# Tail columns moved into the first retention chunk, x tiles used in order of arrival, squares summed on TensorE

## The chip, the cores and the metric

One Trainium2 chip, all 8 NeuronCores, one launch of the same program on every core with different data. The metric is the device time of the slowest core in microseconds (us). Engines below: TensorE (PE; its loads of stationary values are PEld), VectorE (DVE), ScalarE (ACT), GpSimd (POOL), and SyncE (SP), which only issues DMAs here. Each takes its own instructions in program order and waits on semaphores.

## What is computed

One inference step of one hybrid layer for 1024 prompt frames and 32 sample frames (which have 512 cached frames), in fp32, D = 1024:

```python
def mixer_inputs(h, w_in, pos):
    z = jnp.einsum('btd,de->bte', h, w_in)          # h = rms_norm(x, norm1)
    q_r, k_r = rope(p[0]), rope(p[1]); v_r = p[2]; g_r = p[3]      # retention, 4 heads x 128
    q_a, k_a = rope(p[4]), rope(p[5]); v_a = p[6]                  # attention, 8 heads x 64
    q_i = rope(p[7]); k_i = rope(p[8])              # indexer: 8 query heads x 64, one key of 64 a frame
    w_i = p[9]                                      # and 8 weights a frame

def indexer_scores(qi, ki, wi):
    dots = jnp.einsum('bqhd,bld->bqhl', qi, ki) * IDX_DH ** -0.5
    return jnp.einsum('bqhl,bqh->bql', jax.nn.relu(dots), wi * IDX_HEADS ** -0.5)
# every query keeps its top 256 (sample: 136) admissible keys by these scores and attends over them;
# beside it the retention heads; then x += W_o [ret ; att]; x += W_down relu(rms_norm(x) W_up)^2; y = rms_norm(x)
```

(shortened.) The last 72 columns of W_in, the indexer's key and weights, are called the tail.

## The kernel before

**Tiles and cores.** Each core owns one prompt tile of 128 frames (T_OWN) and 4 sample frames (T_MINE); own means these 132 rows. It computes keys and values of all frames itself: the own tile, the sample's 32 rows (T_SMP) and the seven other prompt tiles 0 to 6. There is no traffic between cores. x comes in already transposed, as columns (8 blocks of 128 contraction rows).

**Weights.** W_in is cut into chunks of 256 columns, 1 MB each: Q 0 to 7 (own queries and gate), R 0 to 3 (key and value of one retention head), A 0 to 3 (keys and values of two attention heads), and the tail as a chunk of 72 columns. Then O, U and D, the output and MLP chunks. R, A, the tail and Q 2 to 7 are split: ScalarE copies the rounded high part (`split`), GpSimd or VectorE subtracts to get the low part (`low`), and a tile product (`tile_product`, L1183) is 24 fp32r matmuls, three for each of 8 contraction blocks. x tiles are split in the same way (`prep`): GpSimd multiplies by the norm gain (L1126; VectorE does it for the own columns), ScalarE copies the high part (L901), VectorE subtracts (L1622). Chunks in WHOLE (Q 0 and 1) are not split: 8 fp32 matmuls, which the profile shows as 16 (L1217). The sample's rows are 8 fp32 matmuls in four groups of the array (`sm`, L1230), copied out to `small_groups` and summed by a selection matrix (L1195).

**Row norms.** For 1/rms, x is loaded a second time as rows (`load_rows`, `x_rows` and `heads_out`), and ScalarE squares each tile with an accumulated sum into `ssq` (`rows`, L914; 128 x 1024, ten of them). VectorE and ScalarE turn groups of sums into scales (`rstd`), which are applied at the copy out of PSUM.

**Indexer.** The tail products (`tail`, L1254) compute the tail transposed: 72 rows out, 448 frames at a time, for all seven x tiles at once, so they wait for the last of them. ScalarE copies them to `tail_turned`, TensorE turns them back (`tt`), VectorE scales and ropes the keys, TensorE transposes them (`kidx`), and they are split. The 32 `dots` (L1296: 16 of 128 x 512 for the prompt, then 8 pairs of 4 x 512 and 4 x 32 for the sample) go through ScalarE's relu (L999, four buffers) and are summed on VectorE (L1684 to L1688). Then VectorE searches the threshold of the top keys (`select`, L1513 to L1590), a serial chain of some 118 us that opens with the copy L1522. The masking of the first attention scores (L1348 on TensorE, L1708 on VectorE) waits for it, and each set of scores for the masking of the one before.

**Order.** `timeline()` writes one list of items; every engine runs through it and takes its part of each item. `later(n, item)` puts an item behind the n-th next product. Three PSUM banks rotate over products, picks and turnings (`bank_ready`): a product waits until ScalarE has copied out the one three before it. DMAs are issued by SP in the order of its own code. `load_w` waits until the slot's last chunk is used, `load_cols` until the x tile four before is split (four slots). Ahead of the selection the list runs: Q 0, Q 1, R 0 own, the tail, R 0 tiles 0 to 2, then the dots with Q 2, Q 3 and R 0 tile 3 between them; behind it, under the selection, R 0 tiles 4 to 6 and the chunks A 0, R 1, Q 4, R 2.

Of the kernel before, what the change touches and what calls it, by code (L numbers as in the profile page):

```python
# [84 lines left out]
def raw_slot(c):  # L85

    if c < 3:
        return (0, 1, RAW)[c]
# [1864 lines left out]
```

## Time and profile before

| | us |
|---|---|
| median of 3 runs (lowest, highest) | 582.03 (580.87, 584.59) |
| the profiled execution | 580.73 |
| its span on the slowest core (6) | 578.8 |
| spans of all cores | 573.4 to 578.8 |
| busy: PE, PEld, DVE, ACT, POOL | 505.6, 456.0, 277.3, 222.9, 225.3 |

The span runs from the first to the last instruction of the core; what is missing to the execution's time lies around it. Busy shares are means over stages with different limits, so the rows below are read by stage. In rows of the trace the first two numbers are start and length in us from the start of the span, x24 is a count of merged instructions, and square brackets hold the idle time before and what ended it. PEclk is the granted TensorE clock as a share of full speed.

### The profile page before, as it was taken

What the parts mean: (1) busy time and instruction counts of PE and PEld (TensorE: products, weight loads), DVE (VectorE), ACT (ScalarE), POOL (GpSimd) and SP (SyncE); (2) the same over time, 40 slices, a digit from 0 to 9 for tenths busy, and PEclk for the clock granted to TensorE, in tenths of its full rate; (3) what the DMA queues carried; (4) which work ended last, traced back from release to release, by engine and by line L of the source; (5) the groups of instructions that cost most, each with busy time, mean ns of one, the idle gap of its engine ahead of it and who ended that gap; (6) DMA issues with size and microseconds to landing.
All of it is one profiled execution on the core that took longest, in us unless ns stands there. A gap on an engine that the chain in (4) does not pass through costs nothing.

```text
span 578.8 us, 10606 instructions; the slowest of 8 cores (573.4 to 578.8 us)
## 1 busy us (share of the span) xinstructions
PE 505.6 (87%) x4023; PEld 456.0 (79%) x4023; DVE 277.3 (48%) x620; ACT 222.9 (39%) x548; POOL 225.3 (39%) x391
## 2 busy tenths in 40 slices
PE   2547988689979796999989999999799999999994
PEld 2334966479969696879768969988587999999994
DVE  1385478999999998433442342114534311100002
ACT  2537556443442523453666454334533311100002
POOL 0463143797996565757734444334300000000000
PEclk9877988787979997999998999999889999999997
DMA  8968210202020220221132120061099789995000
GB/s 246 301 187 260 97 41 35 74 1 83 28 85 2 74 74 0 74 78 47 55 112 76 33 95 1 1 230 55 11 293 327 236 296 353 375 316 207 1 1 38
DMA packets 20834, 70.88 MB, mean 122 GB/s; under 512 B 4232, under 2 KB 11272, under 8 KB 14128
## 3 DMA queue, kind: packets, MB, share of 16 engines
q1 hardware_dynamic: 20784, 70.21, 36.2%
q8 instruction: 32, 0.52, 0.4%
q14 instruction: 18, 0.15, 0.1%
HBM read 68.44 MB, written 1.76 MB: 121 GB/s over the span
## 4 chain that ended last, share of the span: by engine, by line
PE 59%; DVE 26%; issue 5%; ACT 4%; DMA 4%; SPq 1%; POOL 1%; ACTq 0%; DVEq 0%
PE psum L1183 20%; PE psum L1174 20%; DVE mask_bias L1513 6%; DVE mask_bias L1554 6%; PE psum L1202 3%; PE psum L1379 3%; DMA idx_score<-in_xT_other 3%; PE psum L1254 2%; PE psum L1348 2%; PE psum L1446 2%; DVE select_state L1532 2%; DVE select_state L1557 1%; DVE select_state L1559 1%; PE psum L1328 1%; DVE x_split L1622 1%
## 5 line engine op out<-in xcount | busy, mean ns | idle before, releaser
L1183 PE MATMUL psum<-w_split,x_split 128*128 128x256 f32 x1344 | 180.0, 294 | 0.4 <-ACT att_qT L901 0.4
L1183 PEld LDWEIGHTS psum<-w_split,x_split 128*128 128x128 f32 x1344 | 172.2, 200 | 2.8 <-ACT att_qT L901 1.4
L901 ACT ACTIVATE z_tiles<-psum,rms 128x256 f32<-128x256 f32 (+1 forms) x64 | 30.2, 472 | 107.8 <-PE psum L1183 101.1
L728 POOL TENSOR_TENSOR rope_tmp<-z_tiles,sin 128x64 f32<-128x64 f32 (+1 forms) x64 | 22.2, 347 | 97.5 <-ACT z_tiles L901 96.5
L1135 POOL TENSOR_TENSOR w_split<-w_raw,w_split 128x1024 fp32r<-128x1024 f32 (+1 forms) x13 | 47.0, 3613 | 31.8 <-ACT w_split L901 31.4
L1174 PE MATMUL psum<-h,w_late 128*128 128x132 f32 x512 | 58.6, 277 | 0.2
L1174 PEld LDWEIGHTS psum<-h,w_late 128*128 128x128 f32 x512 | 57.9, 190 | 0.8 <-DVE h L1808 0.6
L1174 PE MATMUL psum<-u,w_late 128*128 128x132 f32 x512 | 57.8, 276 | 0.0
L1174 PEld LDWEIGHTS psum<-u,w_late 128*128 128x128 f32 x512 | 57.7, 190 | 0.0
L1183 PE MATMUL psum<-w_split,own_split 128*128 128x256 f32 x336 | 48.0, 304 | 8.5 <-DVE w_split L1628 5.2
L1183 PEld LDWEIGHTS psum<-w_split,own_split 128*128 128x128 f32 x336 | 45.4, 210 | 10.2 <-issue 10.2
L730 POOL TENSOR_TENSOR z_tiles<-z_tiles,cos 128x128 f32<-128x128 f32 (+1 forms) x64 | 33.7, 526 | 5.0
L731 POOL TENSOR_TENSOR z_tiles<-z_tiles,rope_tmp 128x128 f32<-128x128 f32 (+1 forms) x64 | 33.5, 523 | 5.0
L1513 DVE TENSOR_SCALAR_CACHE_REDUCE mask_bias<-heads_out,select_state 128x1024 bf16<-128x1024 bf16 (+1 forms) x34 | 33.4, 1021 | 0.6
L1554 DVE TENSOR_SCALAR_CACHE_REDUCE mask_bias<-heads_out,select_state 128x1024 bf16<-128x1024 uint16 (+1 forms) x32 | 33.4, 1081 | 0.6
L1719 DVE TENSOR_TENSOR att_pT<-psum,att_pT 128x512 fp32r<-128x512 f32 (+2 forms) x32 | 12.9, 425 | 35.9 <-ACT att_pT L901 35.6
L1597 DVE SCALAR_TENSOR_TENSOR u_relu<-psum,rstd_mid 128x264 f32<-128x264 f32 x16 | 6.9, 432 | 46.2 <-PE psum L1174 45.8
L1824 DVE TENSOR_TENSOR x<-psum,x 128x264 f32<-128x264 f32 x4 | 1.7, 432 | 55.9 <-PE psum L1174 55.9
L1379 PE MATMUL psum<-att_v_split,att_pT 128*128 128x128 f32 (+2 forms) x208 | 23.9, 255 | 3.9 <-DVE att_pT L1719 3.9
L739 DVE TENSOR_TENSOR att_k_split<-z_tiles,att_k_split 128x128 fp32r<-128x128 f32 (+1 forms) x39 | 14.2, 363 | 26.8 <-ACT att_v_split L901 26.4
L1379 PEld LDWEIGHTS psum<-att_v_split,att_pT 128*128 128x128 f32 (+2 forms) x208 | 20.3, 150 | 8.5 <-DVE att_pT L1719 4.5
L901 ACT ACTIVATE w_split<-w_raw 128x2048 fp32r<-128x2048 f32 (+1 forms) x14 | 25.4, 1814 | 0.9 <-DMA w_raw<-in_w_chunks 0.9
(220 smaller groups left out, 763.4 us busy)
## 6 DMA issues: line engine op xcount, KB each, us to landing
w_late<-in_w_chunks SPq DMA_DIRECT2D x36, 1024.0 KB, 11.3
w_raw<-in_w_chunks SPq DMA_DIRECT2D x15, 1024.0 KB, 6.0
x_in_more<-in_xT_other SPq DMA_DIRECT2D x5, 512.0 KB, 11.6
heads_out<-in_x_other SPq DMA_DIRECT2D x4, 512.0 KB, 7.2
x_rows<-in_x_other SPq DMA_DIRECT2D x3, 512.0 KB, 6.7
w_raw_more<-in_w_chunks SPq DMA_DIRECT2D x1, 1024.0 KB, 15.2
idx_score<-in_xT_other SPq DMA_DIRECT2D x2, 512.0 KB, 11.8
z_tiles<-in_cache_k_att SPq DMA_DIRECT2D x16, 64.0 KB, 1.8
```

Source lines behind the costliest of these rows:

```text
L728: eng.tensor_tensor(b[:, :, 0, :], v[:, :, 1, :], tab(s[0], r, heads, half), ALU.mult)
L730: chain(eng.tensor_tensor(flat_d, flat_x, tab(c, r, 2 * heads, half), ALU.mult))
L731: return eng.tensor_tensor(dst, dst, tmp, ALU.add)
L739: eng.tensor_tensor(ks[0:r, n % KS, :, 1, :].bitcast(F32R), z[:, 0, :, :], ks[0:r, n % KS, :, 0, :], ALU.subtract)
L901: return act.activation(out, in_, ACT.Copy, scale=scale)
L1135: pool.tensor_tensor(lo, raw(c)[:, k, 0:w], hi.bitcast(F32), ALU.subtract).then_inc(w_lo_pool, 1)
L1174: ins = pe.matmul(banks[:, b, 0:OWN], w[:, k, b * P:(b + 1) * P], moving(k), start=first and k == 0, stop=last and k == KT - 1)
L1183: ins = pe.matmul(ps[0:r, bank, 0:w], tile_split(t, a, k), halves[:, b, k, 0:w], start=q == 0, stop=q == len(passes) - 1)
L1202: return pe.transpose(out, src, ident[0:r, 0:r])
L1379: ins = pe.matmul(ps[0:M[k], O_BANK, (n % 4) * P:(n % 4 + 1) * P], pT[0:kr, a, 4 * part + j, 0:M[k]], vs[0:kr, p % 2, t, h, :, :].rearrang ...
L1513: ins = dve.tensor_scalar(view(bias, k), view(upper, k), one(t, k).bitcast(F32), float(KMAX - TOPK[k]), op, ALU.add, accum_out=one(cnt, k))
L1554: ins = dve.tensor_scalar(view(bias, k), view(lower, k), one(low_thr, k), one(above, k), ALU.is_ge, ALU.add, accum_out=one(cnt, k))
```

## The change

- The tail's 72 columns join R 0, which becomes a chunk 328 wide (`WIDE`), loaded and split first, with buffers of its own (`w_split_wide`). ScalarE copies it in two halves, VectorE and GpSimd subtract one each. Its tile products write 328 columns; ScalarE copies 256 of them and then 72 (`tail`). The tail products, `tail_turned` and the turning back are gone. The 4 own sample rows of the tail are picked by one small matmul (`mt`).
- Row loads and their accumulations are gone. ScalarE squares the loaded columns before the gain is applied (`sq`), and TensorE multiplies each squared 128 x 128 block by a column of ones (`ss`: 8 fp32 matmuls with one moving column, two banks), from which the scales are made in five groups instead of three.
- The x tiles are squared, split and used one by one, with R 0's tiles 0 to 6 all ahead of the selection. VectorE applies the gain to tile 0, GpSimd to the others. The gain now waits for the square.
- Q 2 and Q 3 are no longer split. Q 3's own product stands ahead of the last dots.
- The dots begin with the sample's (through two banks), then the prompt's first 512 keys, then its last 512; keys are roped (`kr`) and turned (`kidx`) in four parts. A 0 is split ahead of the last dots.
- `ident` becomes a load of its own; constants and tables are loaded earlier, two slots of late weights change places.

```diff
-WEIGHTS = [("Q", 0), ("Q", 1), ("R", 0), ("tail", 0), ("Q", 2), ("Q", 3), ("A", 0), ("R", 1), ("Q", 4), ("R", 2), ("Q", 5), ("A", 1),
+WEIGHTS = [("R", 0), ("Q", 0), ("Q", 1), ("Q", 2), ("Q", 3), ("A", 0), ("R", 1), ("Q", 4), ("R", 2), ("Q", 5), ("A", 1),
            ("Q", 6), ("Q", 7), ("A", 2), ("R", 3), ("A", 3)]
...
-TAIL_CHUNK = CHUNK_NO[("tail", 0)]
+WIDE = CHUNK_NO[("R", 0)]
+WW = CW + TAIL
...
-LATE_SLOTS = (0, 1, 2, 3, 4, 5, 6, 7, 8, 9, 10, 11)
+LATE_SLOTS = (0, 1, 4, 5, 2, 3, 6, 7, 8, 9, 10, 11)
...
-WHOLE = (CHUNK_NO[("Q", 0)], CHUNK_NO[("Q", 1)])
...
+WHOLE = tuple(CHUNK_NO[("Q", j)] for j in range(4))
...
+DOTS = [(1, h, lo, hi) for h in range(IDX_HEADS) for lo, hi in ((0, 512), (512, KEYS_S))] + \
+       [(0, h, lo, lo + 512) for lo in (0, 512) for h in range(IDX_HEADS)]
+S_DOTS = 2 * IDX_HEADS
+
+
+def dot_bank(n):
+
+    return n % 2 if n < S_DOTS else n % 3 if n < S_DOTS + IDX_HEADS else n % 4
...
+KIDX = [(SEQ, (9, 10, 11, 12)), (SEQ + PAST, (T_SMP,)), (0, (0, 1, 2, 3)), (512, (4, 5, 6, T_OWN))]
...
-GAIN_BY = {t: 0 if t == "q" else 1 for t in COLS}
-RSTD = (2, 3, 10)
+GAIN_BY = {t: 0 if t in ("q", 0) else 1 for t in COLS}
+RSTD = [((T_OWN, T_MINE), 1), ((T_SMP,), 2), ((0, 1), 4), ((2, 3), 6), ((4, 5, 6), 9)]
...
-    tl += [("prep", "q"), ("prep", T_SMP), ("rows", T_OWN), ("rows", T_MINE), ("rstd", 0)]
+    dots = [("dots", n) for n in range(len(DOTS))]
+    tl += [("sq", "q"), ("prep", "q"), ("sq", T_SMP), ("prep", T_SMP)]
+    split_now(WIDE)
+    tl += [("ss", "q"), ("rstd", 0)]
+    product(("sm", "R", 0))
+    tl += [("sq", 0), ("prep", 0), ("ss", T_SMP), ("rstd", 1)]
+    tile("R", 0, T_OWN)
     product(("Q", 0, T_OWN))
+    tl += [("sq", 1), ("prep", 1)]
+    product(("mt",))
+    tile("R", 0, T_SMP)
+    tl += [("ss", 0), ("ss", 1), ("rstd", 2), ("rw",)]
     product(("sm", "Q", 0))
+    tile("R", 0, 0)
+    tl += [("sq", 2), ("prep", 2), ("kr", 0)]
+    product(("Q", 0, T_MINE))
+    tl += [("sq", 3), ("prep", 3)]
+    tile("R", 0, 1)
+    tl += [("qr", 0), ("ss", 2), ("ss", 3), ("rstd", 3)]
+    tile("R", 0, 2)
     product(("Q", 1, T_OWN))
-    tl += [("prep", 0)]
-    split_now(CHUNK_NO[("R", 0)])
+    tl += [("sq", 4), ("prep", 4)]
     product(("sm", "Q", 1))
-    product(("Q", 0, T_MINE))
-    tl += [("prep", 1), ("rows", T_SMP), ("rstd", 1), ("prep", 2), ("prep", 3)]
-    tl += [("prep", 4), ("prep", 5), ("prep", 6), ("rw",)]
-    split_now(CHUNK_NO[("tail", 0)])
-    tile("R", 0, T_OWN)
+    tl += [("pt", 0, 0), ("pt", 0, 1), ("kidx", 0), ("kidx", 1)]
+    tile("R", 0, 3)
+    tl += [("sq", 5), ("prep", 5), ("ss", 4), ("ss", 5)]
     product(("Q", 1, T_MINE))
-    product(("sm", "R", 0))
-    tl += [("rows", 0), ("rows", 1), ("rows", 2), ("rows", 3), ("qr", 0)]
-
-    product(("tail", 0))
-    tile("R", 0, T_SMP)
-    tl += [("pt", 0, 0), ("pt", 0, 1), ("rows", 4), ("rows", 5), ("qr", 1), ("rows", 6), ("rstd", 2)]
-    product(("tail", 1))
-    product(("tail", 2))
-    tl += [("pt", 1, 0), ("pt", 1, 1), ("tt",)]
-    tl.append(("split", CHUNK_NO[("Q", 2)]))
-    tile("R", 0, 0)
-    tile("R", 0, 1)
-    tl += [("low", CHUNK_NO[("Q", 2)]), ("kidx", 0), ("kidx", 1)]
-    tile("R", 0, 2)
-    tl += [("kidx", 2), ("kidx", 3)]
-    dots = [("dots", n) for n in range(len(DOTS))]
-    tl += dots[:8]
+    tl += [("sq", 6), ("prep", 6), ("ss", 6), ("rstd", 4), ("qr", 1)]
+    tl += dots[:8] + [("kr", 1)]
+    tile("R", 0, 4)
+    tl += [("kidx", 2), ("pt", 1, 0), ("pt", 1, 1)]
+    tile("R", 0, 5)
+    tl += dots[8:16]
+    tile("R", 0, 6)
+    tl += dots[16:20]
     product(("sm", "Q", 2))
+    tl += [("kr", 2)] + dots[20:24]
     product(("Q", 2, T_OWN))
-    tl += dots[8:16]
+    tl += [("kidx", 3), ("split", CHUNK_NO[("A", 0)]), ("low", CHUNK_NO[("A", 0)])]
     product(("Q", 2, T_MINE))
-    split_now(CHUNK_NO[("Q", 3)])
-    tl += dots[16:24]
-    tile("R", 0, 3)
-    tl += dots[24:] + [("qr", 2), ("select", 0)]
     product(("sm", "Q", 3))
+    tl += dots[24:28]
     product(("Q", 3, T_OWN))
-    tl += [("pt", 2, 0), ("pt", 2, 1)]
+    tl += dots[28:] + [("qr", 2), ("select", 0)]
     product(("Q", 3, T_MINE))
-    tl += [("split", CHUNK_NO[("A", 0)]), ("qr", 3), ("low", CHUNK_NO[("A", 0)])]
+    tl += [("pt", 2, 0), ("pt", 2, 1), ("qr", 3)]
     for k in range(2):
         later(3, ("pt", 3, k))
-    chunk("R", 0, (4, 5, 6))
...
+                if kind == "ss":
+                    t = item[1]
+                    group = next(g for g, (tiles, _) in enumerate(RSTD) if (T_OWN if t == "q" else t) in tiles)
+                    if t == "q":
+                        pe.wait_ge(ones_col, 1)
+                    pe.wait_ge(sq_ready, COLS.index(t) + 1)
+                    if group >= 2:
+                        pe.wait_ge(rec_done, group - 1)
+                    for x, cols in ((T_OWN, QC[0]), (T_MINE, QC[1])) if t == "q" else ((t, slice(0, rows(t))),):
+                        col = RMS_COL[x]
+                        for k in range(KT):
+                            ins = pe.matmul(ps[0:rows(x), SUM_BANKS[group % 2], col:col + 1], squares(t)[:, k, cols], one_col[:, :],
+                                            start=k == 0, stop=k == KT - 1)
+                    ins.then_inc(ssq_done, 1)
...
-                if kind == "rows":
-                    i, t = ROWS.index(item[1]), item[1]
-                    act.wait_ge(xrow_in[i % ROW_SLOTS], 16 * (i // ROW_SLOTS + 1))
-                    xr, col = row_slot(i)[0:rows(t), :], RMS_COL[t]
-                    act.activation(xr, xr, ACT.Square, accum_out=ssq[0:rows(t), col:col + 1]).then_inc(ssq_done, 1)
+                if kind == "sq":
+                    t = item[1]
+                    src, _, _ = prep_parts(t)
+                    act.wait_ge(xcol_in[col_slot(t)], cols_loaded(t))
+                    if t in range(2, OTHERS):
+                        act.wait_ge(ssq_done, t + 1)
+                    act.activation(squares(t), src, ACT.Square).then_inc(sq_ready, 1)
...
             load_cols("q")
             sp.dma_start(g12[:, :, :], io["norm_cols"]).then_inc(norm_in, 16)
-            load_w(0)
+            load_w(WIDE)
             load_cols(T_SMP)
-            for i in range(2):
-                load_rows(i)
-            load_w(1)
-            load_w(2)
+            load_w(CHUNK_NO[("Q", 0)])
             load_cols(0)
-            load_rows(2)
+            sp.dma_start(cst[:, :], io["consts"]).then_inc(const_in, 16)
+            sp.dma_start(ident_in, io["ident"]).then_inc(const_in, 16)
             load_cols(1)
-            sp.dma_start(cst[:, :], io["consts"]).then_inc(const_in, 16)
-            sp.dma_start(gcol[:, :], io["gain_cols"]).then_inc(gain_in, 16)
-            load_cols(2)
-            load_w(3)
-            load_cols(3)
             sp.dma_start(cos[:, :, :], io["cos"]).then_inc(table_in, 16)
             sp.dma_start(sin[:, :, :], io["sin"]).then_inc(table_in, 16)
+            load_cols(2)
+            load_cols(3)
+            load_w(CHUNK_NO[("Q", 1)])
+            sp.dma_start(ki[:, 9:, :], io["cache_k_idx"].rearrange("(t p) d -> p t d", p=P)).then_inc(ki_in, 16)
             for t in range(4, OTHERS):
                 load_cols(t)
-            loaded = 4
-            for i in range(3, len(ROWS)):
-                load_rows(i)
-            sp.dma_start(ki[:, 9:, :], io["cache_k_idx"].rearrange("(t p) d -> p t d", p=P)).then_inc(ki_in, 16)
+            sp.dma_start(gcol[:, :], io["gain_cols"]).then_inc(gain_in, 16)
+            load_w(CHUNK_NO[("Q", 2)])
+            load_w(CHUNK_NO[("Q", 3)])
+            load_w(CHUNK_NO[("A", 0)])
+            loaded = CHUNK_NO[("R", 1)]
...
-                    copy(tile_out(item), ps[0:r, n % 3, 0:CW], rms[0:r, 2, col:col + 1]).then_inc(z_read, 1)
+                    ins = copy(tile_out(item), ps[0:r, n % 3, 0:CW], rms[0:r, 2, col:col + 1])
+                    if CHUNK_NO[item[0:2]] == WIDE:
+                        ins = copy(tail[0:r, col, :], ps[0:r, n % 3, CW:WW], rms[0:r, 2, col:col + 1])
+                    ins.then_inc(z_read, 1)
```

The first place is the start of TensorE's program. Before (`w_raw,x_own_cols` are the own products of Q 0 and 1, `own_split` R 0's, `x_split,w_split 72x448` the tail's):

```order
L1217 MATMUL psum<-w_raw,x_own_cols 128x256 x8
L1230 MATMUL psum<-w_raw,x_sample_cols 32x256 x8
L1217 MATMUL psum<-w_raw,x_own_cols 128x256 x8
L1230 MATMUL psum<-w_raw,x_sample_cols 32x256 x8
L1195 MATMUL psum<-small_groups,consts 4x256
L1183 MATMUL psum<-w_split,own_split 128x256 x24
L1195 MATMUL psum<-small_groups,consts 4x256
L1230 MATMUL psum<-w_raw_more,x_sample_cols 32x256 x8
L1254 MATMUL psum<-x_split,w_split 72x448 x24
```

Now (`one` marks the sums of squares, `w_split_wide` the tiles of R 0, `w_raw,x_own_cols` Q 0):

```order
L1246 MATMUL psum<-one,heads_out 128x1 x8
L1246 MATMUL psum<-one,heads_out 4x1 x8
L1280 MATMUL psum<-w_raw_more,x_sample_cols 32x328 x8
L1246 MATMUL psum<-one,heads_out 32x1 x8
L1211 MATMUL psum<-w_split_wide,own_split 128x328 x24
L1266 MATMUL psum<-w_raw,x_own_cols 128x256 x8
L1254 MATMUL psum<-small_groups,consts 4x72
L1224 MATMUL psum<-small_groups,consts 32x328
L1246 MATMUL psum<-one,x_rows 128x1 x16
L1280 MATMUL psum<-w_raw,x_sample_cols 32x256 x8
L1211 MATMUL psum<-w_split_wide,x_split 128x328 x24
```

R 0's own tile stands ahead of Q 0 and Q 1, its tile 0 follows a few products later, and nothing waits for all x tiles any more.

The second place is ScalarE's program from the x tiles to the indexer. Before (`x_split` is the copy of an x tile's high part, `x_rows,ssq` and `heads_out,ssq` the squares of rows):

```order
L901 ACTIVATE x_split<-x_in_more 128x8x128
L914 ACTIVATE x_rows,ssq<-x_rows 32x1024
L918 ACTIVATE rms<-rms 128x1
L901 ACTIVATE x_split<-x_in_more 128x8x128 x2
L901 ACTIVATE x_split<-idx_score 128x8x128
L901 ACTIVATE x_split<-x_in_more 128x8x128 x2
L901 ACTIVATE ident_r<-consts 128x128
L901 ACTIVATE w_split<-w_raw 128x8x72
L901 ACTIVATE ret_own_kv<-psum,rms 128x256
L901 ACTIVATE own_z<-psum,rms 4x256
L901 ACTIVATE small_groups<-psum 128x256
L914 ACTIVATE x_rows,ssq<-x_rows 128x1024
```

Now, for x tiles 5 and 6 and up to the first dots (`z_tiles` and `tail` are the two copies of an R 0 tile, L928 the squares, `heads_out<-psum` the relu):

```order
L914 ACTIVATE z_tiles<-psum,rms 128x256
L914 ACTIVATE tail<-psum,rms 128x72
L928 ACTIVATE x_rows<-x_in_more 128x1024
L914 ACTIVATE x_split<-x_in_more 128x8x128
L914 ACTIVATE own_z<-psum,rms 4x256
L914 ACTIVATE ret_k_weighted<-z_tiles,consts 128x128
L928 ACTIVATE x_rows<-x_in_more 128x1024
L914 ACTIVATE x_split<-x_in_more 128x8x128
L934 ACTIVATE rms<-rms 128x1 x3
L914 ACTIVATE q_split<-own_z 128x4x64
L914 ACTIVATE q_split<-own_z 4x4x64
L1020 ACTIVATE heads_out<-psum 4x512
```

The six remaining x copies stood in a row with one square between them; now each has its square right ahead, stands behind the copies of R 0's tiles and Q 1's own rows, and ahead of the dots' first relu.

## Rows read from the trace of the kernel before

**Rows 1.** Spans and clock of the first and the last core to end.

```profile
core 2: 573.4 us, clock 0.938
...
core 6: 578.8 us, clock 0.933
```

**Rows 2.** Timeline of VectorE on core 2, then 6: the selection's opening copy.

```profile
101.91 1.70 DVE L1522 COPY heads_out<-idx_score 128x1024 uint16<-128x1024 uint16 x2
...
106.27 1.71 DVE L1522 COPY heads_out<-idx_score 128x1024 uint16<-128x1024 uint16 x2
```

**Rows 3.** Timeline of TensorE at the selection's end (core 6, as all that follow).

```profile
226.91 2.07 PE L1348 MATMUL psum<-att_kT,att_qT 128*128 128x512 f32 x4 [4.62 <-DVE att_low L1708]
```

**Rows 4.** Busy time by stretch: PE, PEld, DVE, ACT, POOL; PEclk, DMA share, GB/s.

```profile
10.00:20.00 10.00, 9.72 (x51) 7.37 (x51) 0.34 (x2) 4.43 (x8) 0.62 (x1) 1.00 1.00 316
...
40.00:47.00 7.00, 0.00 (x0) 0.00 (x0) 4.08 (x6) 3.95 (x8) 3.02 (x3) 0.53 0.98 301
...
sum 106.00, PE 72.41 PEld 55.66 DVE 61.89 ACT 56.60 POOL 40.48; mean PE 8.05 PEld 6.18 DVE 6.88 ACT 6.29 POOL 4.50
```

**Rows 5.** Chain of waits ahead of the selection: start us, us, what.

```profile
47.17 6.66 PE psum L1254 x24
```

**Rows 6.** Timeline of TensorE, front stage.

```profile
10.28 5.12 PE L1217 MATMUL psum<-w_raw,x_own_cols 128*128 128x256 f32 x16 [10.28 <-DMA w_raw<-in_w_chunks]
...
16.33 3.72 PE L1217 MATMUL psum<-w_raw,x_own_cols 128*128 128x256 f32 x16
...
55.23 5.03 PE L1254 MATMUL psum<-x_split,w_split 128*72 128x448 f32 x24
...
82.27 1.07 PE L1230 MATMUL psum<-w_raw,x_sample_cols 128*32 128x256 f32 x16
...
86.58 3.95 PE L1296 MATMUL psum<-idx_kT,idx_qT 128*128 128x512 f32 x16
...
90.99 1.18 PE L1296 MATMUL psum<-idx_kT,idx_qT 128*4 128x512 f32 x8
...
95.17 4.59 PE L1183 MATMUL psum<-w_split,x_split 128*128 128x256 f32 x24
...
136.32 8.87 PE L1183 MATMUL psum<-w_split,x_split 128*128 128x256 f32 x72
```

**Rows 7.** Timeline of TensorE's sums by ones; of weight loads with 4 moving columns.

```profile
455.46 1.96 PE L1464 MATMUL psum<-x_sq,ones 128*128 128x132 f32 x16
...
457.26 0.95 PE L1174 MATMUL psum<-h,w_late 128*128 128x132 f32 x7
...
63.22 0.32 PEld L1202 LDWEIGHTS psum<-consts,q_split 4*128 4x128 f32 x4 [0.17 <-issue]
```

**Rows 8.** Timeline of ACT, POOL and DVE: steps of the x tiles, rope, a low part.

```profile
43.78 1.06 ACT L901 ACTIVATE x_split<-x_in_more 128x1024 fp32r<-128x1024 f32 x1 [3.05 <-POOL x_in_more L1126]
...
47.53 1.04 ACT L914 ACTIVATE heads_out<-heads_out 128x1024 f32<-128x1024 f32 x1
...
21.76 1.90 POOL L1126 TENSOR_TENSOR idx_score<-idx_score,norm_gains 128x1024 f32<-128x1024 f32 x1 [10.16 <-DMA idx_score<-in_xT_other]
...
69.21 0.46 POOL L731 TENSOR_TENSOR z_tiles<-z_tiles,rope_tmp 128x128 f32<-128x128 f32 x1
...
93.68 4.55 POOL L1135 TENSOR_TENSOR w_split<-w_raw,w_split 128x2048 fp32r<-128x2048 f32 x1 [14.04 <-ACT w_split L901]
...
44.87 1.23 DVE L1622 TENSOR_TENSOR x_split<-x_in_more,x_split 128x1024 fp32r<-128x1024 f32 x1 [2.88 <-ACT x_split L901]
```

**Rows 9.** Timeline of VectorE: first and last of a rope, the sample's sums.

```profile
47.04 0.27 DVE L728 TENSOR_TENSOR q_split<-own_z,sin 128x128 f32<-128x128 f32 x1
...
49.73 0.41 DVE L731 TENSOR_TENSOR own_z<-own_z,q_split 4x256 f32<-4x256 f32 x1
...
94.05 4.62 DVE L1686 TENSOR_SCALAR idx_score<-heads_out,idx_w 4x512 f32<-4x512 f32 x2 [0.70 <-ACT heads_out L999]
...
98.62 7.43 DVE L1688 SCALAR_TENSOR_TENSOR idx_score<-heads_out,idx_w,idx_score 4x512 f32<-4x512 f32 x14
```

More of the change, by code:

```diff
@@ L98, in split_slot, with split_before @@
         return None
-    return c % 2 if c <= CHUNK_NO[("tail", 0)] or c == CHUNK_NO[("Q", 3)] else (c + 1) % 2
+    return None if c == WIDE else (c + 1) % 2
+def split_before(c):
+    return next((b for b in range(c - 1, -1, -1) if b == WIDE or split_slot(b) == split_slot(c)), None)
 def before_in(slot_of, c):
@@ L111 @@
 SHARED = CHUNK_NO[("Q", 5)]
+HALVES = (slice(0, KT // 2), slice(KT // 2, KT))
 def hi_count(c):
-    return sum(b not in WHOLE for b in range(c + 1))
+    return sum(b not in WHOLE and b != WIDE for b in range(c + 1))
 def low_blocks(c, engine):
@@ L121, in low_blocks @@
         return None
-    if c >= SHARED:
-        return (slice(0, KT // 2), slice(KT // 2, KT))[engine]
-    return slice(0, KT) if (c <= CHUNK_NO[("tail", 0)]) == (engine == 0) else None
+    if c >= SHARED or c == WIDE:
+        return HALVES[engine]
+    return slice(0, KT) if engine == 1 else None
 def low_count(c, engine):
@@ L384, in last_use @@
     name, n = WEIGHTS[c]
-    return max(v for i, v in PRODUCTS.items() if i[0] == name and (name == "tail" or i[1] == n))
+    return max(v for i, v in PRODUCTS.items() if i[0] == name and i[1] == n)
 def picked(sm):
@@ L396, in raw_use @@
         return max(PRODUCTS[("sm",) + WEIGHTS[c]], PRODUCTS[WEIGHTS[c] + (T_OWN,)])
[L397 removed]
+    return PRODUCTS[("sm",) + WEIGHTS[c]]
 def col_slot(t):
@@ L1280, in _ @@
-                    if n < 3:
-                        for i in range(4):
-                            ins = turn(bank[:, i * P:(i + 1) * P], ki[:, 4 * n + i if n < 2 else 9 + i, :], P)
-                    else:
-                        ins = turn(bank[:, 0:DEC], ki[0:DEC, T_SMP, :], DEC)
+                        pe.wait_ge(rec_done, len(RSTD))
+                    bank = ps[0:IDX_D, S0 + n, :]
+                    for i, t in enumerate(tiles):
+                        r = key_rows(t)
+                        ins = turn(bank[:, i * P:i * P + r], ki[0:r, t, :], r)
@@ L1603, in _ @@
                 if kind == "rstd":
-                    part = rstd_cols(item[1])
-                    dve.wait_ge(ssq_done, RSTD[item[1]])
-                    normal((rms[:, 0, part], rms[:, 1, part]), ssq[:, part], P).then_inc(rec_done, 1)
+                    tiles, summed_tiles = RSTD[item[1]]
+                    dve.wait_ge(ssq_done, summed_tiles)
+                    for t in tiles:
+                        col = slice(RMS_COL[t], RMS_COL[t] + 1)
+                        ins = dve.tensor_scalar(rms[0:rows(t), 0, col], ps[0:rows(t), SUM_BANKS[item[1] % 2], col], 1.0 / D, EPS, ALU.mult, ALU.add)
+                    chain(ins)
+                    for t in tiles:
+                        col = slice(RMS_COL[t], RMS_COL[t] + 1)
+                        ins = dve.reciprocal(rms[0:rows(t), 1, col], rms[0:rows(t), 0, col])
+                    ins.then_inc(rec_done, 1)
                 elif kind == "rw":
-                    dve.wait_ge(const_in, 16)
+                    dve.wait_ge(const_in, 32)
                     dve.wait_ge(rstd_done, 1)
@@ L1662, in _ @@
                     dve.wait_ge(w_idx, 1)
+                elif kind == "kr":
+                    first, last = ((0, 4), (4, OTHERS))[item[1] - 1]
+                    dve.wait_ge(z_read, TILE_USES[("R", 0, last - 1)])
+                    x = tail[:, 3 + first:3 + last, 0:IDX_D].rearrange("p t (s e) -> p t s e", s=2)
+                    b = ki_tmp[:, first * IDX_D:last * IDX_D].rearrange("p (t s e) -> p t s e", t=last - first, s=2)
+                    out = ki[:, first:last, :].rearrange("p t (s e) -> p t s e", s=2)
+                    for q in range(2):
+                        dve.tensor_tensor(b[:, :, q, :], x[:, :, 1 - q, :], sin[:, first:last, q, 0:64:2], ALU.mult)
+                        ins = dve.tensor_tensor(out[:, :, q, :], x[:, :, q, :], cos[:, first:last, 0:64:2], ALU.mult)
+                    chain(ins)
+                    dve.tensor_tensor(out, out, b, ALU.add).then_inc(ki_roped, 1)
                 elif kind == "kidx":
                     n = item[1]
-                    w, first = (512, 512 * n) if n < 3 else (DEC, SEQ + PAST)
+                    first, tiles = KIDX[n]
+                    w = sum(key_rows(t) for t in tiles)
                     dve.wait_ge(ki_hi, 2 * n + 2)
@@ L1927 @@
         own, mine = xp[c * P:(c + 1) * P], xs[c * OWN_S:(c + 1) * OWN_S]
-        given = {**same, "x_own": own, "x_mine": mine, "x_other": np.concatenate(tiles),
-                 "xT_own": turned(np.concatenate([own, mine])), "xT_other": np.stack([turned(t) for t in tiles]), **constants(c)}
+        given = {**same, "xT_own": turned(np.concatenate([own, mine])), "xT_other": np.stack([turned(t) for t in tiles]), **constants(c)}
         cores.append({f"in_{k}": np.ascontiguousarray(v) for k, v in given.items()})
```

267 lines of the change are left out of this document (121 added, 146 removed).

## The prediction, made before the changed kernel ran

> **What bounds the kernel now.** I began with the spans of all cores and, beside them, the moment at which each core's VectorE starts to select keys (the 1.70 us copy of the scores, L1522). Core 2 starts it at 101.91 us and ends at 573.4; core 6, the slowest, at 106.27 and ends at 578.8 [rows 1, 2]. That is 471.5 and 472.5 us from there to the end (first and last of eight cores that all show it). So a microsecond in front of the selection is a microsecond of the whole. Why this is so shows at the other end of the selection: TensorE's second set of attention scores (L1348) starts at 226.91 after 4.62 us of idle time, ended by VectorE's masking of the first set (L1708), which needs the selection's result [rows 3]. TensorE's filler under the selection has slack, so work that moves out from under the selection to a place ahead of it is paid for.
>
> Ahead of it, to 106 us, TensorE is busy for only 72.4 us, and from 40 to 47 it does nothing and its granted clock is 0.53 [rows 4]. The chain of waits goes through the x tiles to the tail product, for which all seven must be split, and which starts at 47.17 [rows 5]. From there on TensorE works almost without a gap. The question is therefore what the new order makes of the time before 47 us, and what it adds behind.
>
> **The TensorE sum.** The prices: a tile product of 24 instructions with 256 columns takes 8.87/3 = 2.96 us, one with 448 columns 5.03 us, that is 2.1 columns per ns in both; with 328 columns I take 24 x 328/2.1 = 3.7 us. A whole-chunk product of 16 instructions takes 3.72, the sample product 1.07, sixteen 512-column instructions of the dots 3.95, so 0.5 for a prompt dot, and eight of the sample's, four dots, 1.18, so 0.3 a dot [rows 6].
>
> Removed: the tail products (5.03 twice, the own part and the turning with some 4). Added: 72 columns on eight tiles (8 x 0.75 = 6.0); the squares' sums; and, moved ahead of the last dot, three R 0 tiles (11.1) and the Q 3 products (3.7 + 1.1). In the order, from the first wide product to the last dot, there are eight wide tiles (29.8), four whole-chunk products (14.9), four sample products (4.3), seven sums of squares, 16 prompt dots (7.9), 16 sample dots (4.7) and some 8 us of picks, turnings and state products.
>
> A sum of squares has one moving column but loads 128 columns of stationary values sixteen times. The before kernel has no such form. Nearest are the sums by ones at L1464: sixteen instructions from 455.46, the next group from 457.26, 0.113 each [rows 7]. From below, four loads of 128 columns for 4 moving ones take 0.32 us, 0.08 each [rows 7]; these belong to turnings. I take 0.113 (L1464's is the same form, a product with ones): 1.8 us a tile, 12.6 for seven; 1.3 and 9.0 is the lower end. Here the Trainium skill can be read two ways, in "TensorE: Matmul & The Clock Gate": its section on loading the stationary operand gives columns/1.2 ns, 107 ns for 128, whatever is then streamed; its section on the back-to-back gap gives about 60 cycles for 1 to 64 columns, 25 ns. By the first a tile would cost 1.7 us, by the second 0.4; the row at 80 ns a load stands against the second.
>
> All this is 29.8 + 14.9 + 4.3 + 12.6 + 7.9 + 4.7 + 8 = 82 us of TensorE without a wait.
>
> **When it can start.** Queued ahead of the wide chunk's last byte are 0.54 + 1.34 MB, where 1.59 MB were through at 10.28 [rows 6]; at 0.316 MB per us [rows 4] it lands at 11.3 and the sample's columns at 11.8. ScalarE squares these, then copies the chunk in halves (1.3 each from 1.04 per 1024 elements) to 14.5; GpSimd's half of the low part is 1312 elements at 4.55 us per 2048 [rows 8], 2.9, so 17.5. The x tiles 0 to 3 then land by 17, 20, 25 and 27 and are not what is waited for. 17.5 + 82 = 99.5 would be the end of the dots if TensorE never waited, 7 us ahead of now.
>
> **Why it will wait.** An x tile now costs ScalarE a square of 1.04, then an idle wait for GpSimd's gain of 1.90, then the copy of 1.06, and VectorE 1.23 behind it [rows 8]: 5.3 us in series, in which ScalarE, taking its work in order, does nothing else for 4.1. Behind this stand the copies out of PSUM that free TensorE's three banks, the dots' relus and the next square. On GpSimd the gain stands behind the rope of the tile before (four operations like the 0.46 us one, 1.7 in all [rows 8]), whose input is a ScalarE copy. Before, the x tiles' copies stood in a row with no product between them. The walk, each engine in its printed order, with 0.05 for a handoff:
>
> R 0 own from 17.5 to 22.5 (a microsecond more than 3.7, for the clock after idle time), Q 0 to 26.3. Only then comes ScalarE to square tile 1, 28; its sum is done at 30.7, the sample product at 31.8, R 0 tile 0 at 35.7, its copies at 36.3. Tile 2: square 37.3, rope then gain 39.9, copy 41.0. Tile 3: square 42.7 after a copy and a weighting, gain 44.7, copy 45.8, low 47.1. Now VectorE's rope of the indexer's queries, 3.1 us from 47.04 to 50.14 [rows 9], to 50.2, and ScalarE's half of that split to 50.9. The scales, the copies of R 0 tile 2 and Q 1, some 0.5 each, and a weighting, which waits for GpSimd's rope of tile 2, take until 55.4. Tile 4: square 56.4, gain 58.3, copy 59.4. Only behind it is the sample's copy, for which TensorE has waited since 56.2; R 0 tile 3 runs from 60.8 to 64.5. Tile 5: square 66.2, rope and gain 68.8, copy 69.9. Tile 6: square 71.5, gain 73.5, copy 74.5, low 75.8. Scales 77.3, meanwhile the second rope to 79.8, its split, and only at 80.5 the first relu: TensorE, done with the last sum at 73.3, idles for 7.
>
> Then the first eight sample dots at VectorE's pace, 7.43 us for 14 [rows 9], so 4.2; R 0 tile 4 to 88.0; turnings and copies to 90.3; tile 5 to 94.0; eight sample dots to 98.2; tile 6 to 101.9; four prompt dots, the sample product, four dots to 107.5; Q 2 to 111.2; the last keys turned, copied, subtracted, 114.3; four dots, Q 3, four dots, 122.0; the last relu and sums 123.7. Tiles 4 and 6 stand behind sparse dots; such a tile took 4.59 at 95.17 where 2.96 is the pace [rows 6]. Part of it is hidden behind ScalarE; I add 1.3. The selection starts at **125.0**, against 106.3.
>
> **What costs nothing.** The row loads (4.3 MB) go, but DMA was not what TensorE waited for behind 47 us. The separate accumulations of ScalarE (ten squares) are only exchanged for nine. Q 2 and Q 3 need no split: 1.9 on ScalarE and 4.55 on GpSimd each, both of which were idle under the dots. Two late weight slots change place; they are loaded while TensorE still works on retention, as before. If that cover were gone, one load of 1 MB, 3.3 us at that 0.316 MB per us, would show ahead of the last stages. Under the selection some 13 us less filler (three R 0 tiles and the Q 3 products at their present prices) means more idle time before the first scores, whose clock fall is in the 472 already once (2.07 us at 226.91 [rows 3]).
>
> **The sum.** 125.0 - 106.3 = +18.7 on the profiled execution's 580.7 (span 578.8) is 599.4. The median is 1.3 above that execution, so 600.7.
>
> **The rivals.** *The chain is looser than I walk it* (0.15): half of the 24 us of waits is absorbed, say because GpSimd's gain runs while ScalarE still works. Selection at 111 to 116, 587 to 592. For it: each single wait is only a few us; against: every one is in the printed order. *No change that shows* (0.10): selection within 5.8 us of 106.3, 576 to 588. The change would then have used the idle time before 47 us and given it all back. *TensorE is never short of work* (0.05, the side of faster): the x chain of 5.3 us per tile hides under TensorE's 82/7 = 11.7 us per tile, and the dots end at 99.5, the sums at 101: 582.0 - 5.3 = 576.7, and 573.1 if a sum of squares costs its lower 1.3 us. It decides as soon as the selection starts before 100.5. Against it is that ScalarE reaches the square of tile 1 only after Q 0, and that of tile 4 only after Q 1. By the Trainium skill's 25 ns ("TensorE: Matmul & The Clock Gate", back-to-back gap) a sum of squares would cost 0.4 and this case would gain 9.8 us more; of the 0.05 I give that no more than 0.01. *Worse* (0.12): the clock stays low through all the gaps, and an instruction of VectorE that starts late for no wait in the trace (two such sums took 4.62 us at 94.05 where 14 took 7.43 [rows 9]), falls into the chain and not beside it: 606 to 613. *My walk* has 0.58, 592 to 606.
>
> **Range and chances.** One percent is 5.8 us, about what a measurement of this kernel tells from no change. Faster by more than that, below 576.2: 0.05. Within it: 0.12. Slower: 0.83. The range 586 to 611 leaves out about 0.2. If slower, the likeliest case alone is 592 to 606.
>
> **What would show it.** In the changed profile: the first wide product at 17 to 18 us (else the loads are wrong); R 0 tile products at 3.7 us and sums of squares at 1.8; the first relu of the dots near 80, with ScalarE's idle time before its x copies ended by GpSimd; TensorE's gaps near 56, 68 and 73; the copy that opens the selection at 125; from there 472 us to the end on each core. I am wrong if the selection starts before 112, or if the 472 has changed by more than 3: then slack has moved and the moves, not the start, decide.

## The result and the profile after

| | before | after |
|---|---|---|
| times, us | 582.03, 580.87, 584.59, 585.8 | 607.27, 619.68, 608.37, 662.71 |
| the profiled execution | 580.73 | 607.27 |
| its span on the slowest core | 578.8 (core 6) | 605.5 (core 7) |
| selection starts, that core | 106.27 | 140.36 |
| from there to the end | 472.5 | 465.1 |

The change makes the kernel slower: the ratio of the times is 1.0431, 95% interval 1.0368 to 1.0493. In 619.68 and 662.71 some cores ran at a lower granted clock than in the others, and the ratio leaves them out. The prediction was 600.7 us with a range of 586 to 611; the undisturbed times, 607.27 and 608.37, lie in the range, some 7 us above the point and just above the 592 to 606 of the case that I held likeliest.

The following views show where it went. First the moment at which VectorE begins to select, the last sums of the dots ahead of it, on the slowest core and on core 0. These rows answer [rows 2]; the columns are start, length, engine, line, operation, and in brackets the idle time before.

```profile
129.15 4.11 DVE L1711 SCALAR_TENSOR_TENSOR idx_score<-heads_out,idx_w,consts 128x512 f32<-128x512 f32 x1 [1.65 <-ACT heads_out L1020]
133.37 6.78 DVE L1715 SCALAR_TENSOR_TENSOR idx_score<-heads_out,idx_w,idx_score 128x512 f32<-128x512 f32 x7
...
140.36 1.26 DVE L1545 COPY heads_out<-idx_score 128x1024 uint16<-128x1024 uint16 x2
...
134.44 1.26 DVE L1545 COPY heads_out<-idx_score 128x1024 uint16<-128x1024 uint16 x2
```

The spans of the same two cores, from the view of all cores, which answer [rows 1]:

```profile
core 0: 599.5 us, clock 0.925
...
core 7: 605.5 us, clock 0.917
```

605.5 - 140.36 = 465.1 and 599.5 - 134.44 = 465.1. On the other six cores it is 465.1 to 465.2 as well, where before it was 471.2 to 472.5. So the end still hangs on the start of the selection, but by 465.1 and not by 472. The slowest core's +26.7 us is +34.1 ahead of the selection and -7.4 behind it.

Second, what TensorE does up to there. The view groups instructions by line over the stretch from 0 to 140.36 us on core 7: count, busy time, mean ns of one, and idle time before them.

```profile
L1211 PE MATMUL psum<-w_split_wide,x_split 128*128 128x328 f32 x168 | 35.0, 378 | 2.1 <-ACT small_groups L914 2.1
L1246 PE MATMUL psum<-one,x_rows 128*128 128x1 f32 x112 | 20.0, 311 | 1.8 <-ACT x_rows L928 1.8
L1320 PE MATMUL psum<-idx_kT,idx_qT 128*128 128x512 f32 (+2 forms) x64 | 16.1, 387 | 9.1 <-ACT heads_out L1020 7.8 <-DVE idx_kT L1696 1.3
...
L1211 PE MATMUL psum<-w_split_wide,own_split 128*128 128x328 f32 x24 | 6.5, 460 | 1.7 <-POOL w_split_wide L1161 1.7
```

The same view of the kernel before, up to 106.27 us on core 6:

```profile
L1296 PE MATMUL psum<-idx_kT,idx_qT 128*128 128x512 f32 (+2 forms) x64 | 14.7, 375 | 3.6 <-ACT heads_out L999 2.1 <-DVE idx_kT L1669 1.3
L1183 PE MATMUL psum<-w_split,x_split 128*128 128x256 f32 x96 | 13.7, 306 | 0.0
L1254 PE MATMUL psum<-x_split,w_split 128*72 128x448 f32 x48 | 11.7, 406 | 10.7 <-DVE w_split L1628 10.7
```

The idle time that the change was able to remove is there to see (10.7 us ahead of the tail products), and it is gone. Against it stand 41.5 us in eight wide tiles (the seven of x are 35.0, where four narrower ones and the tail products of x took 13.7 + 11.7 = 25.4) and 20.0 us in seven sums of squares, and the idle time ahead of the dots has grown from 3.6 to 9.1 us.

Third, TensorE's timeline on core 7, for the size of single products:

```profile
5.67 4.02 PE L1246 MATMUL psum<-one,heads_out 128*128 128x1 f32 x32 [5.67 <-ACT heads_out L928]
...
17.85 6.51 PE L1211 MATMUL psum<-w_split_wide,own_split 128*128 128x328 f32 x24 [1.72 <-POOL w_split_wide L1161]
...
28.51 5.13 PE L1246 MATMUL psum<-one,x_rows 128*128 128x1 f32 x32
...
35.44 4.75 PE L1211 MATMUL psum<-w_split_wide,x_split 128*128 128x328 f32 x24
...
40.64 3.87 PE L1211 MATMUL psum<-w_split_wide,x_split 128*128 128x328 f32 x24
...
80.87 3.57 PE L1246 MATMUL psum<-one,x_rows 128*128 128x1 f32 x16 [1.79 <-ACT x_rows L928]
...
89.66 1.07 PE L1320 MATMUL psum<-idx_kT,idx_qT 128*4 128x512 f32 x4 [4.29 <-ACT heads_out L1020]
...
93.94 6.07 PE L1211 MATMUL psum<-w_split_wide,x_split 128*128 128x328 f32 x24
...
101.38 3.87 PE L1211 MATMUL psum<-w_split_wide,x_split 128*128 128x328 f32 x24
```

One wide tile takes 3.87 us in two of these rows and 4.75 to 6.51 in the others. Busy time and granted clock by stretch say why for all but the first of them; the columns are those of [rows 4], for two sums, the tile behind them, the sums of tile 6, the first dots, and tiles 4 and 5:

```profile
46.82:52.75 5.93, 5.93 (x34) 5.93 (x33) 5.49 (x15) 2.20 (x4) 3.40 (x4) 0.57 0.52 134
52.75:58.76 6.01, 6.01 (x25) 6.01 (x26) 3.30 (x12) 1.02 (x4) 0.65 (x2) 0.57 0.91 304
...
80.87:84.30 3.43, 3.43 (x16) 3.43 (x17) 0.32 (x1) 1.06 (x1) 1.90 (x1) 0.50 0.00 0
84.30:93.94 9.64, 4.11 (x17) 1.33 (x18) 7.01 (x23) 2.99 (x11) 0.00 (x0) 0.50 0.00 0
93.94:100.00 6.06, 6.06 (x29) 6.06 (x28) 2.14 (x7) 0.66 (x2) 0.00 (x0) 0.60 0.00 0
101.38:105.00 3.62, 3.62 (x26) 3.62 (x25) 1.37 (x2) 1.20 (x3) 0.94 (x3) 1.00 0.02 5
```

In 46.82 to 52.75 TensorE is busy for all of 5.93 us, mostly with loads of stationary values and one moving column each, and its granted clock is 0.57, close to the lower of its two levels (1.2 GHz, a half). The wide tile behind it runs at 0.57 too and takes 6.01 us. At 80.87 the sums of tile 6 run at 0.50, so do the sparse dots, and tile 4 behind them still at 0.60 (6.07 us). Tile 5, behind tile 4 and its turnings, has the full clock and takes 3.87.

The first wide tile, at 17.85, is another matter. It takes 6.51 us on this core and 5.37 to 6.29 on the others, and the granted clock of that stretch is shown as 1.00. The profile shows 1.00 for the idle time at the start of the span too, so whether that tile ran at full clock stays open.

```profile
17.85:28.51 10.66, 10.66 (x45) 9.43 (x45) 2.63 (x4) 2.61 (x6) 1.50 (x4) 1.00 0.96 314
28.51:30.35 1.84, 1.84 (x18) 1.84 (x17) 0.00 (x0) 0.75 (x1) 0.92 (x1) 1.00 0.47 187
30.85:33.64 2.79, 2.79 (x18) 2.77 (x21) 1.19 (x1) 1.82 (x4) 0.86 (x2) 0.50 0.00 0
17.85:135.47 117.62, 102.56 (x551) 86.41 (x551) 48.27 (x102) 47.96 (x107) 33.73 (x46) 0.80 0.22 70
```

These rows, from core 7 too, hold what bears on the cause of the low clock. TensorE is busy at every moment from 17.85 on, the sums of tiles 0 and 1 start at 28.51, and between 30.35 and 30.85, in their midst, the granted clock goes from 1.00 to 0.50. So this fall had no wait ahead of it. On the other seven cores the same 32 instructions stand at 1.00 from end to end and take 3.73 us, 0.117 each, and not 5.13. The last row is the whole stretch from the first wide tile to the last dot: 102.6 us busy, 15.1 idle, mean clock 0.80.

### The profile page after: what moved, and what is told of

Its sections match the earlier page's. It is cut to its first block, busy times and chain, and to the rows that moved or that the text cites. A ratio compares the mean times of both kernels' runs of the same rounds, so it can differ in the third digit from the quotient of the medians.

```text
span 605.5 us, 10729 instructions; the slowest of 8 cores (599.3 to 605.5 us)
## 1 busy us (share of the span) xinstructions
PE 529.6 (87%) x4071; PEld 478.3 (79%) x4071; DVE 266.8 (44%) x634; ACT 219.2 (36%) x549; POOL 211.7 (35%) x389
## 4 chain that ended last, share of the span: by engine, by line
PE 64%; DVE 22%; ACT 5%; issue 4%; POOL 2%; DMA 2%; SPq 0%; ACTq 0%; DVEq 0%; POOLq 0%
PE psum L1211 23%; PE psum L1202 19%; DVE mask_bias L1536 6%; DVE mask_bias L1577 6%; PE psum L1403 3%; PE psum L1231 3%; PE psum L1246 3%; PE psum L1266 2%; PE psum L1372 2%; PE psum L1320 2%; PE psum L1470 2%; DVE select_state L1555 2%; DMA x_sample_cols<-in_xT_sample 2%; PE psum L1280 1%; PE psum L1352 1%
## 5 line engine op out<-in xcount | busy, mean ns | idle before, releaser
L1211 PE MATMUL psum<-w_split,x_split 128*128 128x256 f32 x1176 | 153.8, 289 | 0.0
L1211 PEld LDWEIGHTS psum<-w_split,x_split 128*128 128x128 f32 x1176 | 146.5, 195 | 2.3 <-ACT att_qT L914 0.8
L1161 POOL TENSOR_TENSOR w_split<-w_raw,w_split 128x1024 fp32r<-128x1024 f32 (+1 forms) x11 | 37.9, 3448 | 26.2 <-ACT w_split L914 25.9
L1211 PE MATMUL psum<-w_split,own_split 128*128 128x256 f32 x264 | 36.5, 298 | 3.3 <-POOL w_split L1161 3.3
L1211 PEld LDWEIGHTS psum<-w_split,own_split 128*128 128x128 f32 x264 | 34.5, 202 | 3.8 <-issue 3.8
L1211 PE MATMUL psum<-w_split_wide,x_split 128*128 128x328 f32 x168 | 35.0, 378 | 2.1 <-ACT small_groups L914 2.1
L1211 PEld LDWEIGHTS psum<-w_split_wide,x_split 128*128 128x128 f32 x168 | 33.2, 243 | 3.5 <-ACT small_groups L914 2.2
L1372 PE MATMUL psum<-att_kT,att_qT 128*128 128x512 f32 (+2 forms) x64 | 16.0, 372 | 20.0 <-DVE att_low L1735 17.6
L1073 ACT ACTIVATE att_probs<-att_probs,att_low 128x1024 f32<-128x1024 f32 (+1 forms) x16 | 15.2, 951 | 38.6 <-DVE att_low L1735 38.6
L1372 PEld LDWEIGHTS psum<-att_kT,att_qT 128*128 128x128 f32 (+1 forms) x64 | 8.3, 145 | 24.2 <-DVE att_low L1735 18.0
```

What stands on the lines that cost most here:

```text
L1161: pool.tensor_tensor(lo, raw(c)[:, k, 0:w], hi.bitcast(F32), ALU.subtract).then_inc(w_lo_pool, 1)
L1211: ins = pe.matmul(ps[0:r, bank, 0:w], tile_split(t, a, k), halves[:, b, k, 0:w], start=q == 0, stop=q == len(passes) - 1)
L1372: ins = pe.matmul(scores[0:M[k], a:b], qaT[:, part, 2 * p + h, QC[k]], kT[:, h, BASE[k] + a:BASE[k] + b], start=part == 0, stop=part == 1)
```

## A wait between VectorE and GpSimd

Most of the 7 us that come back behind the selection's start on the slowest core go with a wait that both traces show to a few hundredths of a microsecond. In the kernel before, five small operations of VectorE inside the selection take 1.7 to 4.4 us where their like take 0.2. VectorE on core 6:

```profile
121.12 4.29 DVE L1532 TENSOR_SCALAR select_state<-select_state 128x2 uint32<-128x2 f32 x1
...
133.16 1.28 DVE L1513 TENSOR_SCALAR_CACHE_REDUCE mask_bias<-heads_out,select_state 128x1024 bf16<-128x1024 bf16 x1
...
135.16 2.44 DVE L1532 TENSOR_SCALAR select_state<-select_state 128x2 uint32<-128x2 f32 x1
...
168.19 4.41 DVE L1559 SCALAR_TENSOR_TENSOR select_state<-select_state 128x2 f32<-128x2 f32 x1
...
197.78 3.57 DVE L1557 TENSOR_SCALAR select_state<-select_state 128x2 f32<-128x2 f32 x1
...
208.91 1.70 DVE L1557 TENSOR_SCALAR select_state<-select_state 128x2 f32<-128x2 f32 x1
```

GpSimd on the same core, all of its low parts in that stretch (other instructions stand between them):

```profile
120.77 4.61 POOL L1135 TENSOR_TENSOR w_split<-w_raw,w_split 128x2048 fp32r<-128x2048 f32 x1
...
133.02 4.56 POOL L1135 TENSOR_TENSOR w_split<-w_raw,w_split 128x2048 fp32r<-128x2048 f32 x1 [2.53 <-ACT w_split L901]
...
168.02 4.57 POOL L1135 TENSOR_TENSOR w_split<-w_raw,w_split 128x2048 fp32r<-128x2048 f32 x1 [0.62 <-ACT w_split L901]
...
196.81 4.52 POOL L1135 TENSOR_TENSOR w_split<-w_raw,w_split 128x2048 fp32r<-128x2048 f32 x1 [2.38 <-ACT w_split L901]
...
208.18 2.40 POOL L1135 TENSOR_TENSOR w_split<-w_raw,w_split 128x1024 fp32r<-128x1024 f32 x1
```

Each pair ends together: 125.41 and 125.38, 137.60 and 137.58, 172.60 and 172.59, 201.35 and 201.33, 210.61 and 210.58. The reducing passes between (133.16, 1.28 us as always) are not held up while GpSimd works; only the small operation behind them is, and it waits until GpSimd's whole instruction is over. The Trainium skill, "SBUF — State Buffer", section "SBUF: two separate sides", states a mechanism that would do this: VectorE and GpSimd share one pair of ports, and an instruction of GpSimd, or one of VectorE that works in a two-port mode or has two inputs in SBUF, takes it for its whole length while the other engine blocks. The trace agrees, with the five pairs above; which mode the small operations ran in it does not show. So do [rows 8] and [rows 9]: the low part at 93.68 ends at 98.23, and the two sums of VectorE at 94.05 end at 98.67. That is the late instruction that the prediction took for one without a wait.

Now the kernel after. VectorE on core 7, the same kind of row inside the selection:

```profile
152.32 4.21 DVE L1555 TENSOR_SCALAR select_state<-select_state 128x2 uint32<-128x2 f32 x1
...
185.29 3.20 DVE L1555 TENSOR_SCALAR select_state<-select_state 128x2 uint32<-128x2 f32 x1
...
212.88 3.10 DVE L1580 TENSOR_SCALAR select_state<-select_state 128x2 f32<-128x2 f32 x1
```

and GpSimd's low parts on core 7:

```profile
128.16 4.55 POOL L1161 TENSOR_TENSOR w_split<-w_raw,w_split 128x2048 fp32r<-128x2048 f32 x1 [10.15 <-ACT w_split L914]
...
151.90 4.61 POOL L1161 TENSOR_TENSOR w_split<-w_raw,w_split 128x2048 fp32r<-128x2048 f32 x1 [0.95 <-ACT w_split L914]
...
183.86 4.60 POOL L1161 TENSOR_TENSOR w_split<-w_raw,w_split 128x2048 fp32r<-128x2048 f32 x1 [0.63 <-ACT w_split L914]
...
211.43 4.52 POOL L1161 TENSOR_TENSOR w_split<-w_raw,w_split 128x2048 fp32r<-128x2048 f32 x1 [2.39 <-ACT w_split L914]
...
223.90 2.42 POOL L1161 TENSOR_TENSOR w_split<-w_raw,w_split 128x1024 fp32r<-128x1024 f32 x1
```

Before, the late operations last 4.29 + 2.44 + 4.41 + 3.57 + 1.70 = 16.4 us; after, 4.21 + 3.20 + 3.10 = 10.5. Less the 0.2 that each would take anyway, that is 15.4 and 9.9, and the 5.5 us between them are most of the 6.3 by which the selection got shorter: from its start to the second scores it was 226.91 - 106.27 = 120.6 us [rows 2, 3], and is 254.70 - 140.36 = 114.3. A 0's low part is the one that left the selection, since the change splits A 0 ahead of the last dots. The short one at 223.90 now falls beside reducing passes and delays nothing.

That holds for the slowest core, and not in full for the others. On cores 0 and 2 to 5 before, the late operations add up to 13.7 to 14.2 us, and the selection part was 118.1 to 118.3 and not 120.6. But from the second scores to the end these cores took 353.1 to 353.3 us and not 351.9. TensorE on core 2 before:

```profile
220.22 1.19 PE L1348 MATMUL psum<-att_kT,att_qT 128*128 128x512 f32 x4 [0.44 <-DVE att_low L1708]
```

It waits 0.44 us here where core 6 waits 4.62. So on these cores about 3 to 3.5 of some 6.2 us that came back are late operations, and 2.3 lie behind the second scores, in a part that no row here takes apart.

And A 0's low part did not become free. At 128.16 it runs into the first sum of the last eight dots: the row at 129.15 takes 4.11 us where a sum of that shape takes 1.02 or less, and ends 0.55 after GpSimd does (133.26, 132.71). On all eight cores this row is 4.11 or 4.12 long and ends 0.54 to 0.56 after its low part. So at most 3.1 us of the start are this wait, and by the next row rather 2, for the last four dots were not ready earlier:

```profile
133.61 1.21 ACT L1020 ACTIVATE heads_out<-psum 128x512 f32<-128x512 f32 x2
```

The first relu of these four ends at 134.2, and four sums of 6.78 / 7 = 0.97 us from there end at 138.1, where the last one ended at 140.2 (an estimate from these rows). Nor is it a new kind of wait ahead of the selection. The kernel before had one there too: Q 3's low part [rows 8] held two sums for 4.62 us where two take 1.06 [rows 9], 3.6 us too long, and the change removed it with Q 3's split. Against the kernel before, this wait adds nothing to the start; against the walk of the prediction, which has none, it does.

That VectorE's small operations are short of instructions is the rival reading of such rows. Against it stand the common ends; nothing in the traces speaks for it.

TensorE's filler under the selection has shrunk, as forecast: the second scores are preceded by 16.55 us of idle time and not by 4.62 [rows 3], on the timeline of TensorE, core 7:

```profile
254.70 2.08 PE L1372 MATMUL psum<-att_kT,att_qT 128*128 128x512 f32 x4 [16.55 <-DVE att_low L1735]
```

It cost nothing: the scores take 2.08 us, as before (2.07), and from there to the end it is 350.8 us after and 351.9 before (350.7 to 350.9 and 350.9 to 353.3 over the cores).

## The x chain

ScalarE on core 7, steps of x tiles 2 and 6 and the first relu; these answer [rows 8]:

```profile
40.80 1.06 ACT L928 ACTIVATE x_rows<-x_in_more 128x1024 f32<-128x1024 f32 x1
44.74 1.06 ACT L914 ACTIVATE x_split<-x_in_more 128x1024 fp32r<-128x1024 f32 x1 [2.88 <-POOL x_in_more L1151]
...
82.89 1.06 ACT L914 ACTIVATE x_split<-x_in_more 128x1024 fp32r<-128x1024 f32 x1 [2.07 <-POOL x_in_more L1151]
...
88.41 0.72 ACT L914 ACTIVATE q_split<-own_z 128x256 fp32r<-128x256 f32 x2 [2.26 <-DVE own_z L755]
89.03 0.65 ACT L1020 ACTIVATE heads_out<-psum 4x512 f32<-4x512 f32 x2
```

Square, idle wait for GpSimd's gain, copy: the wait is 2.07 to 2.88 us for each of the six tiles whose gain GpSimd applies. Then the second rope of the indexer's queries (2.26 us of idle time at 88.41) stands ahead of the first relu, which TensorE's dots await for 4.29 us at 89.66.

## Experiments

No kernel beside these two was run on the chip in this case, so no expectation is on record and nothing but the two profiles stands behind the causes. What follows from the traces alone is a reading, even where ends agree to 0.03 us. Three edits to the changed kernel would tell the open questions apart; none was tried, and the figures with them are worked out after the result.

The first asks what the sums of squares cost with all that hangs on them, by summing one block of eight (the norms would then be taken over 128 of the 1024 values, so the output isn't the reference's):

```diff
-                        for k in range(KT):
+                        for k in range(1):
```

(The `stop` mark would have to go to the first block too.) TensorE would have 7/8 of 20.0, that is 17.5 us, less to do; how much of it the start of the selection gains depends on the waits. If the sums pull the clock down, as the fall at 30.35 to 30.85 suggests, the tiles behind them would run near 3.87 us as well; if the waits do it elsewhere, tiles at 5 to 6 us would remain.

The second moves A 0's split behind the selection's start:

```diff
-    tl += [("kidx", 3), ("split", CHUNK_NO[("A", 0)]), ("low", CHUNK_NO[("A", 0)])]
+    tl += [("kidx", 3)]
...
-    tl += dots[28:] + [("qr", 2), ("select", 0)]
+    tl += dots[28:] + [("qr", 2), ("select", 0), ("split", CHUNK_NO[("A", 0)]), ("low", CHUNK_NO[("A", 0)])]
```

By the shared port the selection would start 2 to 3 us sooner and its own part would be some 4 us longer again, so the total would move by 2 us at most. If the row at 129.15 were late for another reason, it would stay late.

The third puts the second rope of the indexer's queries behind the first eight dots, which need only the first four heads:

```diff
-    tl += [("sq", 6), ("prep", 6), ("ss", 6), ("rstd", 4), ("qr", 1)]
-    tl += dots[:8] + [("kr", 1)]
+    tl += [("sq", 6), ("prep", 6), ("ss", 6), ("rstd", 4)]
+    tl += dots[:8] + [("qr", 1), ("kr", 1)]
```

It would show whether the 4.29 us ahead of 89.66 are gained or return as a wait for the later heads.

## Why the prediction was nearly right, and where it missed

**The frame.** That the end hangs on the start of the selection held on all eight cores. So did the sign and the outline of the mechanism: moved work and a serial x chain ahead of the selection. The shares did not, as the terms below show: more work and less waiting than I walked.

**472 us behind it: wrong.** I had written that I am wrong if this changed by more than 3; it changed by 7.4. The step at fault is "What costs nothing". It counted GpSimd's low parts by GpSimd's own time alone, and the move of A 0's, which left the selection, stands nowhere in the walk. VectorE is late where such a part meets its small operations, so the move gave some 5.5 us back on the slowest core, and not through TensorE's slack. That slack, 4.62 us in [rows 3], was there on core 6 but only 0.44 on core 2.

**The start, 125.0 forecast, 140.36 measured** (134.20 to 140.36 over the cores). The walk was right up to the first wide product, 17.5 forecast and 17.85 measured. Then:

- *Wide tiles* were priced at 3.7 us, which is nearly right at full clock (3.87). Eight of them took 35.0 + 6.5 = 41.5 us and not 29.8, with 1.0 and 1.3 added elsewhere for a low clock: 9.4 us too few, of which some 2.6 are the first tile's, whose cause stays open.
- *Sums of squares* were priced at 1.8 us a tile, 12.6 for seven. They took 20.0: 2.6 at a mean clock of 0.70, 3.6 at 0.50. The first 32 instructions, at 5.67, took 0.126 each, and the 32 of tiles 0 and 1 took 0.117 each on the seven cores whose clock stayed at 1.00, close to my 0.113 of [rows 7]; the price was one of the full clock, and most of the sums ran below it. Here I was 7.4 us short. The 1.7 us of the Trainium skill ("TensorE: Matmul & The Clock Gate", loading the stationary operand) is as close to the 1.87 a tile on those seven cores and as far from the rest. Its 25 ns, by the section on the back-to-back gap, is not seen in any of these rows.
- *The x chain* has its waits for the gain where I put them, but they cost less: TensorE idled for 15.1 us from the first wide tile to the last dot, where the walk has 122.0 - 17.5 - 82 - 1 = 21.5. The first relu came at 89.03 against 80.5, behind a last sum of squares that ended at 84.4 and not at 73.3.
- *The last sums* were taken at their pace, 1.7 us behind the last dot; they took 4.9, and the wait for A 0's low part is 2 to 3.1 of it.

Together: 0.35 for the first wide tile's start, 102.6 - 82 - 2.3 = 18.3 for TensorE's work (16.8 of it tiles and sums of squares), -6.4 for its idle time and +3.2 for the last sums make the 15.4 by which the start is later than forecast.

**The sum.** 15.4 too little ahead, 7.4 too much behind, on the slowest core: 8.0. That is 607.3 where the sum for the profiled execution was 599.4 (the rest of the difference is rounding and what lies around the span). Two errors partly cancelled, and so did too much waiting and too little work inside the start; the point was closer than its steps, by luck.

**The rivals.** The one I called worse (0.12, 606 to 613) came nearest to both things that happened: a low clock, though it returned to full between its falls (mean 0.80), and an instruction of VectorE that ends late inside the chain. Its time holds the result and my likeliest case does not quite. I should have given it more: [rows 4] already show a granted clock of 0.53 in the kernel before. The looser chain, no change and the faster side fell, all by a selection that starts at 134.20 at the earliest.

## What to carry to other kernels

Price a small matmul at the clock it will itself run at: here a sum with one moving column took 0.117 us an instruction at a clock of 1.00 and 0.22 us at 0.50, and the full-width tiles behind it paid as well. Before work is moved to an engine because that engine is idle, look at what its long instructions hold up on the other engine: a 4.5 us subtraction on GpSimd cost VectorE up to 4.2 us under the selection and 3.1 ahead of it. Where a serial chain sets the end, split the time at the chain's start and check both parts on every core.
